# Filling two attention stages with projection chunks, in a two-block transformer kernel on one core

### What does this kernel compute?

```python
h = rms_norm_2(x, g_mix[l])
qa, ka, va, qb, kb, vb, qc, kc, vc = jnp.split(h @ w_in[l], cuts, axis=-1)
...                                   # 6 differential, 4 block and 6 dilated heads of 128
o_a = diff_attention(...)             # two softmaxes per head, then rms_norm_2(o, sub_g) * (1 - lam_init)
o_b = moba_attention(...)
o_c = dilated_attention(...)
x = x + jnp.concatenate([o_a, o_b, o_c], -1) @ w_out[l]
x = x + memory_cross_attention(rms_norm_2(x, g_cross[l]), rms_norm_2(mem, g_mem[l]), w_cq[l], w_ckv[l], w_co[l])
x = x + conv_glu_ffn(rms_norm_2(x, g_ffn[l]), w_up[l], conv_w[l], conv_b[l], w_down[l])

def memory_cross_attention(h, mem_n, w_q, w_kv, w_o):     # 256 memory rows, 4 heads of 128
    q = (h @ w_q).reshape(B, S, N_MEM_HEADS, HEAD_DIM)
    kv = (mem_n @ w_kv).reshape(B, -1, 2, N_MEM_HEADS, HEAD_DIM)
    ...                                                   # plain softmax attention
    return o @ w_o
```

### What was edited?

The memory's norm moves ahead of the second attention (its rows into the projection before, its transposes into the last values block). The eight chunks of the memory keys are taken out of the stage behind `w_out_2` and run one each in steps 0 to 7 of the second attention, behind the scores; ScalarE and VectorE split one chunk at the end of each of these steps. The means of the differential heads run in step 10, their reciprocals and scaling in steps 11 to 13, the high part in step 15, the low part in step 16. Four of the eight query chunks run in steps 0 and 1 of the third attention. Since `acc` then holds the projections, the two attentions have two banks for scores instead of four, and one instead of two for probabilities and for outputs. The weights of the memory keys are loaded ahead of `w_out_2`, the bias later.

```diff
+FILL2 = (1, 1, 1, 1, 1, 1, 1, 1) + (0,) * 10
+FILL3 = (2, 2, 0, 0, 0, 0)
+MEANS = 10
...
-        score = [acc[b][:, k * 512:(k + 1) * 512] for b in range(2) for k in range(2)]
+        wide_banks = dict(score=[acc[b][:, k * 512:(k + 1) * 512] for b in range(2) for k in range(2)], probs=tp, outs=ps)
+        beside_blocks = dict(score=ps, probs=tp[0:1], outs=tp[1:2])
...
+            pool.wait_ge(n_inv, MEM_ROWS + 1)
+            pool.dma_start(bias[:, :, :], diagonals).then_inc(b_in, 16)
...
-        AT = [dict(units=HEADS1, comps=[1] * HEADS1, causal=True, m0=0, u0=0, t=t1),
-              dict(units=N_SELF, comps=comps2, causal=True, m0=M1, u0=HEADS1, t=t2),
-              dict(units=N_MEM_HEADS, comps=[1] * N_MEM_HEADS, causal=False, m0=M1 + M2, u0=HEADS1 + N_SELF, t=t2)]
+        AT = [dict(units=HEADS1, comps=[1] * HEADS1, causal=True, m0=0, u0=0, t=t1, **wide_banks),
+              dict(units=N_SELF, comps=comps2, causal=True, m0=M1, u0=HEADS1, t=t2, **beside_blocks),
+              dict(units=N_MEM_HEADS, comps=[1] * N_MEM_HEADS, causal=False, m0=M1 + M2, u0=HEADS1 + N_SELF, t=t2, **beside_blocks)]
...
-            def attend(a, operands, values, scores_extra=None):
+            def attend(a, operands, values, scores_extra=None, fill=lambda s, half: None):
...
+                            room = len(A["score"])
+                            if m >= room:
+                                pe.wait_ge(s_max, m - room + 1)
...
+                    fill(s, 0)
                     if 1 <= s <= N:
                         u = s - 1
                         pe.wait_ge(p_ready, A["u0"] + u + 1)
-                        if A["u0"] + u >= 2:
-                            pe.wait_ge(pt_copy, A["u0"] + u - 1)
+                        room = len(A["probs"])
+                        if A["u0"] + u >= room:
+                            pe.wait_ge(pt_copy, A["u0"] + u - room + 1)
...
+                    fill(s, 1)
                     if s >= 2:
                         u = s - 2
                         pe.wait_ge(pt_copy, A["u0"] + u + 1)
-                        if A["u0"] + u >= 2:
-                            pe.wait_ge(o_lo, A["u0"] + u - 1)
+                        room = len(A["outs"])
+                        if A["u0"] + u >= room:
+                            pe.wait_ge(o_lo, A["u0"] + u - room + 1)
...
-            with pe.Fori(0, 2) as j:
-                n.enter(j, 16)
-                bl.enter(j, 2)
-                for _ in range(2):
-                    tokens(current)
-                n.leave(2)
-                bl.leave(2)
-            for b in range(2):
-                pe.wait_ge(acc_free[b], bl.n // 2)
-            attend(1, operands2, lambda u: lambda kt: v2[:, kt, V_TILE[u] * P:V_TILE[u] * P + P])
-
-            pe.wait_ge(o_sq, N_DIFF)
-            pe.wait_ge(o_lo, HEADS1 + N_SELF)
-
-            def diff_mean(c):
-
-                if c < N_DIFF // 2:
-                    if c >= 2:
-                        pe.wait_ge(ms_root, 8 + c - 1)
-                    pe.matmul(ps[c % 2][:, :], mean[:, :], qk2[:, N_DIFF + 2 * c:N_DIFF + 2 * c + 2, :].rearrange("p a b -> p (a b)"),
-                              start=True, stop=True).then_inc(ms_mm, 1)
-                if 2 * c == KT - N_DIFF:
-                    pe.wait_ge(rnn_lo, 2)
+            tokens(current)
+            tokens(current)
+
+            def mem_rows(c):
+                if c == 2:
+                    spread_rows()
+
+            tokens(current, before=mem_rows)
+            pe.wait_ge(mem_in, 32)
+            tokens(current, before=beside(mem, lambda g: None))
+
+            km_out, km_n = [], Count()
+
+            def km_blocks(s, half):
+
+                for _ in range(0 if half else FILL2[s]):
+                    c = km_n.n % 4
+                    if c == 0:
+                        km_out.append(take())
+                    if km_n.n == 0:
+                        pe.wait_ge(n_lo, 8 * norms.n)
+                    feature_chunk(km_out[-1], xhl, c)
+                    km_n.n += 1
+                if s == MEANS and not half:
+                    pe.wait_ge(o_sq, N_DIFF)
+                    for g in range(N_DIFF // 2):
+                        if g % 2 == 0:
+                            o = take()
+                        mm = pe.matmul(o[:, g % 2 * 512:g % 2 * 512 + 512], mean[:, :],
+                                       qk2[:, N_DIFF + 2 * g:N_DIFF + 2 * g + 2, :].rearrange("p a b -> p (a b)"),
+                                       start=True, stop=True, skip_group_check=True)
+                        mm.then_inc(ms_mm, 1)
+
+            attend(1, operands2, lambda u: lambda kt: v2[:, kt, V_TILE[u] * P:V_TILE[u] * P + P], None, km_blocks)
 
             def mixed(k):
-                return current((k + N_DIFF) % KT)
-
-            tokens(mixed, before=diff_mean)
-            pe.wait_ge(mem_in, 32)
-            tokens(mixed, before=beside(mem, lambda g: None))
-            tokens(mixed)
-
-            def mem_rows(c):
-                if c == 6:
-                    spread_rows()
-
-            tokens(mixed, before=mem_rows)
+
+                hi, lo = mixed_slots((k + N_DIFF) % KT)
+                return mix2[:, hi, :], mix2[:, lo, :]
+
+            def mixed_ready(c):
+
+                if 2 * c < KT - N_DIFF:
+                    pe.wait_ge(o_lo, HEADS1 + N_DIFF + 2 * c + 2)
+                else:
+                    pe.wait_ge(diff_lo, 1)
+
+            tokens(mixed, before=mixed_ready)
+            for _ in range(3):
+                tokens(mixed)
+
+            tokens(current, before=beside(h, added_before()))
             pe.wait_ge(n_lo, 8 * norms.n)
-
-            features(memhl, beside(h, added_before()))
-
-            def h_rows(c):
-                if c == 6:
-                    spread_rows()
-
-            tokens(lambda k: (memh[:, k, :], meml[:, k, :]), before=h_rows)
-            pe.wait_ge(n_lo, 8 * norms.n)
-            features(xhl)
-            for b in range(2):
-                pe.wait_ge(acc_free[b], (bl.n + 1 - b) // 2)
-            attend(2, lambda u, c: (qc[:, u, :], km[:, u, :]), lambda u: lambda kt: vm[:, kt, u * P:u * P + P])
+            qc_out = [take()]
+            for c in range(4):
+                feature_chunk(qc_out[0], hq, c)
+            spread_rows()
+            qc_n, at_qc = Count(), bl.n
+
+            def qc_block(s, half):
+
+                for _ in range(FILL3[s] // 2):
+                    if qc_n.n == 0:
+                        qc_out.append(take())
+                    feature_chunk(qc_out[1], hq, qc_n.n)
+                    qc_n.n += 1
+
+            def operands3(u, c):
+
+                if u % 2 == 0:
+                    q = at_qc - 1 + u // 2
+                    pe.wait_ge(acc_free[q % 2], q // 2 + 1)
+                return qc[:, u, :], km[:, u, :]
+
+            attend(2, operands3, lambda u: lambda kt: vm[:, kt, u * P:u * P + P], None, qc_block)
...
+            consume(8)
+            act.wait_ge(mem_in, 32)
+            norm_rows(mem, junk_a[:, :])
+            with act.Fori(2, 8) as j:
+                n.enter(j, 8, 2)
                 consume(8)
-                n.leave(7)
-            with act.Fori(0, 4) as j:
+                n.leave(6)
+            with act.Fori(0, 3) as j:
                 n.enter(j, 8)
                 consume(8)
-                n.leave(4)
+                n.leave(3)
+            for g in range(KT // 2):
+                consume(1)
+                act.wait_ge(chunk_used, n.n)
+                norm_part(xh, g)
+            norms.n += 1
...
+                    act.activation(mix2[:, mixed_slots(u)[0], :], bank(AT[1], "outs", u)[:, 0:S], ACT.Copy).then_inc(o_hi, 1)
+
+            def km_blocks(s):
+
+                consume(FILL2[s])
+                if s == MEANS:
+                    bl.n += 2
+                    for g in range(N_DIFF // 2):
+                        act.wait_ge(ms_mm, 8 + g + 1)
+                        act.activation(rst2[:, g, :], acc[bl.n % 2][:, g % 2 * 512:g % 2 * 512 + 512], ACT.Sqrt,
+                                       bias=eps[:, 0:1]).then_inc(ms_root, 1)
+                        if g:
+                            act.wait_ge(ms_root, 8 + g + 1)
+                            act.sem_inc(acc_free[bl.n % 2], 1)
+                            bl.n += 1
+                if s == N_SELF - 1:
+                    act.wait_ge(diff_ready, N_DIFF // 2)
+                    act.activation(mix2[:, N_DIFF:2 * N_DIFF, :], qk2[:, 0:N_DIFF, :], ACT.Copy).then_inc(diff_hi, 1)
+
+            attend(1, out2, km_blocks)
+            consume(32)
             bl.n += 4
-            norm_parts(xh, lambda g: consume(1))
+            norm_parts(hq_h, lambda g: consume(1))
             h_done()
             norm_rows(h, junk_c[:, 0, :])
-            consume(16)
-            bl.n += 5
+            bl.n += 1
+            consume(4)
 
             def out3(u):
                 act.wait_ge(o_mm, HEADS1 + N_SELF + u + 1)
```

(187 more changed lines are left out.)

34 lines of the change are left out of this document (1 added, 33 removed).

### Where does the old version spend its time?

One profiled execution on the slowest core, in us unless ns is written; L12 is line 12 of the kernel. 1 busy time (PEld: TensorE's weight loads), 2 busy tenths in 40 slices (PEclk: granted clock), 3 DMA queues, 4 the chain that ended last, 5 costly groups with the idle time before them and its releaser, 6 DMA issues.

```text
span 2397.2 us, 31362 instructions
## 1 busy us (share of the span) xinstructions
PE 2251.8 (94%) x11443; PEld 1701.1 (71%) x11443; DVE 1340.3 (56%) x1760; ACT 902.1 (38%) x1197; POOL 25.7 (1%) x32
## 2 busy tenths in 40 slices
PE   8999789799999999899999769989999999999997
PEld 7888568544444443678888548867888888878886
DVE  7679845422222223646555566647777777764443
ACT  4465344311111111544333454434434334333332
POOL 1000000100000000000000000000000000000000
PEclk9999999899999999999999889999999999999999
DMA  8655335499999999466556315544665555666663
GB/s 289 188 158 163 106 115 178 176 395 404 407 406 406 405 407 406 122 202 204 185 184 193 105 36 176 181 126 151 187 187 186 184 185 186 187 185 194 193 193 124
DMA packets 301285, 519.26 MB, mean 217 GB/s; under 512 B 24032, under 2 KB 196096, under 8 KB 292224
## 3 DMA queue, kind: packets, MB, share of 16 engines
q1 hardware_dynamic: 298272, 505.51, 62.2%
q0 software_dynamic: 2912, 12.38, 1.5%
HBM read 515.67 MB, written 5.27 MB: 217 GB/s over the span
## 4 chain that ended last, share of the span: by engine, by line
PE 89%; DVE 7%; ACT 2%; issue 1%; DMA 1%; POOL 0%; DVEq 0%; SPq 0%; ACTq 0%; POOLq 0%
PE acc L611 27%; PE acc L631 25%; PE acc L632 13%; PE ps L952 9%; PE acc L974 5%; PE tp L902 3%; PE tp L914 2%; PE tp L915 1%; DVE rst L1838 1%; PE tp L687 1%; DVE e L1702 1%; DVE sneg L1679 1%; PE tp L767 1%; DMA mw<-in_w_expert_up 1%; DVE wlo L1543 1%
## 5 line engine op out<-in xcount | busy, mean ns | idle before, releaser
L631 PE MATMUL acc<-xhl,whi 128*128 128x512 f32 x2496 | 887.6, 400 | 14.4 <-DVE rxp L1595 6.5
L1159 ACT ACTIVATE whi<-raw 128x1024 fp32r<-128x1024 f32 x572 | 587.6, 1055 | 549.0 <-DMA raw<-in_w_in 189.1
L1543 DVE TENSOR_TENSOR wlo<-raw,whi 128x1024 fp32r<-128x1024 f32 x572 | 673.5, 1221 | 209.7 <-ACT whi L1159 206.1
L632 PE MATMUL acc<-xhl,wlo 128*128 128x256 f32 x2496 | 702.1, 281 | 0.0
L631 PEld LDWEIGHTS acc<-xhl,whi 128*128 128x128 f32 x2496 | 471.5, 189 | 132.7 <-DVE rxp L1595 7.2
L632 PEld LDWEIGHTS acc<-xhl,wlo 128*128 128x128 f32 x2496 | 473.9, 190 | 0.1
L611 PE MATMUL acc<-whi,xhl 128*128 128x512 f32 x1248 | 401.4, 398 | 13.2 <-DVE wlo L1543 10.0
L611 PEld LDWEIGHTS acc<-whi,xhl 128*128 128x128 f32 x1248 | 237.3, 190 | 68.1 <-DVE wlo L1543 12.8
L611 PE MATMUL acc<-wlo,xhl 128*128 128x512 f32 x624 | 245.7, 394 | 0.0
L952 PE MATMUL ps<-mw,xg 128*64 128x512 f32 x1024 | 229.8, 595 | 1.8 <-DMA mw<-in_w_expert_up 1.1
L2003 DVE TENSOR_TENSOR h<-tp,h 128x512 f32<-128x512 f32 x128 | 87.9, 690 | 172.5 <-PE tp L915 171.9
(11 more groups left out here) (343 smaller groups left out, 1839.3 us busy)
## 6 DMA issues: line engine op xcount, KB each, us to landing
raw<-in_w_in SPq DMA_DIRECT2D x352, 256.0 KB, 3.0
raw<-in_w_up SPq DMA_DIRECT2D x352, 256.0 KB, 2.9
mw<-in_w_expert_gate SPq DMA_DIRECT2D x128, 512.0 KB, 7.9
mw<-in_w_expert_up SPq DMA_DIRECT2D x128, 512.0 KB, 8.8
mw<-in_w_expert_down SPq DMA_DIRECT2D x64, 1024.0 KB, 11.1
raw<-in_w_down SPq DMA_DIRECT2D x176, 256.0 KB, 3.3
raw<-in_w_out SPq DMA_DIRECT2D x128, 256.0 KB, 3.3
raw<-in_w_ple_gate SPq DMA_DIRECT2D x64, 256.0 KB, 3.7
```

The lines of the kernel that those rows point to most:

```text
L631: pe.matmul(o.rearrange("p (m n) -> p m n", m=2), wh, ahl[:, :, k, :], start=first, stop=False, skip_group_check=True)
L632: return pe.matmul(o[:, S:2 * S], wl, ahl[:, 0, k, :], start=False, stop=last, skip_group_check=True)
L1159: act.activation(whi[:, m % RING, :], raw[:, m % RING, :], ACT.Copy).then_inc(hi_ready, 1)
L1543: dve.tensor_tensor(wlo[:, m % RING, :], raw[:, m % RING, :], whi[:, m % RING, :], ALU.subtract).then_inc(lo_ready, 1)
```

### How long did it take before?

| | before |
|---|---|
| median of 3 runs (lowest to highest) | 2399.51 us (2394.64 to 2400.77) |
| the profiled execution's own time | 2399.04 us |
| span of the profile | 2397.2 us |
| TensorE busy | 2251.8 us, 94% |
| VectorE busy | 1340.3 us, 56% |
| ScalarE busy | 902.1 us, 38% |
| DMA, mean over the span | 217 GB/s |
| mean granted TensorE clock | 0.977 of full |

### What was expected?

TensorE was taken to bound the projections, a loop through VectorE, ScalarE and TensorE the second attention. Keys -23 and +23, norm -8 and +15, third attention even: 7 us slower, 2406 us, range 2389 to 2418.

### What happened to the run time?

The edit cost 0.89% of the run time.

| | before | after |
|---|---|---|
| median (lowest to highest), 9 runs each | 2394.64 us (2384.84 to 2402.86) | 2418.23 us (2408.54 to 2423.07) |
| ratio, 95% interval | | 1.0089 (1.0067 to 1.0111) |
| the profiled execution's own time, span | 2399.04 us, 2397.2 us | 2419.24 us, 2417.4 us |
| TensorE busy | 2251.8 us | 2263.8 us |
| mean granted TensorE clock | 0.977 | 0.969 |

The change costs 0.89%, about 21 us. (2406 us had been forecast against 2399.5; the ratio puts the loss at three times the 7 us forecast, and the median lies just above the range's upper end of 2418.)

The account below looks back on a forecast made before the run.

Parts of the forecast that it names:

- The loop sets the second attention, not TensorE: Second attention: a loop through VectorE, ScalarE and TensorE sets the time, 4.54 us per differential head, 1.37 us waiting for the exponential.
- A split costs 2.3 us a step: End of eight second-attention steps: ScalarE's high part (1.06 us), then VectorE's low part (1.22 us), delay the next maximum; 18 us.
- The keys come out even: Memory keys moved into second attention: about 23 us off TensorE, lost again through 18 us of splits and some 5 us more.
- The norm loses 15 us in the steps and gets 8 back, 7 net: Differential norm inside second attention: serial reciprocals, multiplies, square roots and copy cost some 15 us; about 8 us saved behind it.
- The third attention is even: Third attention: half the queries leave (11.5 us), but four splits and the second row scaling enter its first two steps.
- The other side: Splits overlap maxima, steps grow 1.2 us, TensorE keeps full clock, third attention returns half its queries: 2388 us; chance of faster 0.25.

### Why was the prediction right in its direction and too small?

The main cause of the loss: work of VectorE and ScalarE was put into the steps of the second attention, which are a loop through just these engines, and each such instruction lengthened the step by about its own time. With the norm of the differential heads out of the steps the kernel came down from 1.0089 to 1.0054 of the time before; with the query chunks out of the third attention as well it stayed at 1.0053; with the eight chunk splits out too it was at 1.0011 (0.9991 to 1.0031), so no loss was left that can be told from noise, with the key chunks still in the steps. The norm put into the steps of the kernel before, by itself, cost 0.7% (1.0077 against 1.0007 for the same kernel without it).

The forecast added up 23 us of keys taken off behind the output stage, 23 lost again in the filled steps, 15 lost by the norm in the steps, 8 gained in the output stage and nothing for the third attention: 7 us lost. The same terms in the traces are 22.6 off, 20.4 and 22.9 lost, 8.6 gained and 9.2 lost: 21.3 us, where the times say 21. So two terms were too small in the trace, the norm in the steps by 8 us and the third attention by 9, and the range, 29 us wide, met the outcome only at its upper end.

Point by point:

- **The loop sets the second attention, not TensorE.** Right. Before, a differential head took 4.54 us, and TensorE was busy 38 of the stretch's 68 us. That idle time looked like room for 23 us of memory keys, but with the chunks came splits, which the other two engines had to make within the loop.
- **A split costs 2.3 us a step, since ScalarE's part waits for its output work and VectorE's for ScalarE.** Right: the pitch of the filled differential steps went from 4.54 to 7.27 us, 2.7 us more. With the splits moved out, and the key chunks still in the steps, it was 4.87 us.
- **The keys come out even (23 us off, 23 us on).** Near in the trace, short in the times. In the trace the attention up to the transposes of step 9 grew by 20.4 us against 22.6 us of keys taken out behind it. With the norm and the query chunks put back, so that only the keys and their splits were left in the steps, the kernel was still 0.53% slower (0.38 to 0.68), 12.7 us; the trace of an execution of 2396.8 us, 8 us below that kernel's median, accounts for about 7 of them, counting the 4 us of moved transposes in front of the attention and 3.5 in the third attention. Where the rest lies isn't shown.
- **The norm loses 15 us in the steps and gets 8 back, 7 net.** The mechanism was right and the 15 was too small: from step 9 on the attention grew by 22.9 us, and the output stage gave back 12.6, of which about 4 are transposes of the memory rows that only moved. By the times the norm is worth 8 us (taken out of the changed kernel) to 17 (put into the one before), each good to some 7 to 9 us. The 22.9 us are these. The step behind the square roots is 7.2 us longer, not just the 4.1 of a reciprocal and its multiply, because the next exponential starts only 4.8 us after the first of two table loads, with three square roots between them. The two steps behind that are 5.0 us longer each, 4.1 us by the reciprocal and multiply and about 1 us beside TensorE's lower clock (granted 0.50). The step of the means is 3.4 us longer; the means took 3.7 us in it, begun at 0.50, and 2.7 at full clock where the norm was put into the kernel before. The last two steps, at 0.50 as well, add 2.5. The Trainium skill, "ScalarE: Activation LUTs", section "What ACT_TABLE_LOAD costs", gives 1283 ns for a load and a drain of about 1380 ns with it. The trace agrees on the load, 1.28 us each; a gap as long as the drain isn't to be seen in it, since the exponential starts 1.30 us after the start of its load, and that load 0.16 us after the last square root.
- **The third attention is even.** This step failed in the trace: from the end of the output stage to the first `w_co` product it took 77.2 us after, against 68.0 before (90.6 less 22.6 us of keys). Heads 0 and 1 have the held chunks in their steps, heads 2 and 3 can't start before these are done, and TensorE's order puts the score of head 2 ahead of the value products of heads 0 and 1. So when the chunks are done, everything waits for VectorE's splits and row scaling, and the transposes of heads 0 and 1 lie 10.2 us apart instead of 3.1. The rest takes longer than the whole attention did (22.0 us; before, 19.7 from the last query chunk). TensorE's timeline after (the last two are the transposes of heads 1 and 2), then before:

```profile
1607.29 2.04 PE L778 MATMUL ps<-km,qc 128*128 128x256 f32 x4 [3.16 <-DVE qc L1661]
1610.94 1.11 PE L792 MATMUL tp<-ident,e 128*128 128x128 f32 x4 [1.60 <-DVE e L1769]
1617.07 1.11 PE L792 MATMUL tp<-ident,e 128*128 128x128 f32 x4 [1.60 <-DVE e L1769]
```

```profile
1596.38 0.66 PE L767 MATMUL tp<-ident,e 128*128 128x128 f32 x4 [1.60 <-DVE e L1702]
1600.36 0.66 PE L767 MATMUL tp<-ident,e 128*128 128x128 f32 x4 [1.60 <-DVE e L1702]
```

The 6.1 us between heads 1 and 2, instead of 4.0, are not the chunks' doing. With the norm alone put into the second attention of the kernel before, no chunk stands in the third, and the same two heads lie 6.1 us apart too, their transposes as slow:

```profile
1608.59 1.12 PE L775 MATMUL tp<-ident,e 128*128 128x128 f32 x4 [1.60 <-DVE e L1721]
1614.72 0.66 PE L775 MATMUL tp<-ident,e 128*128 128x128 f32 x4 [1.60 <-DVE e L1721]
```

There the granted clock of the third attention was 0.84; with nothing but the fewer banks it was 1.00, and the two lay 4.0 us apart. So part of the 9.2 us is the clock. Putting the queries back shortened the stretch by 4 to 7 us in two traces, but moved the times of neither kernel (1.0093 against 1.0089, 1.0053 against 1.0054). What the held queries are worth stays open.

- **The other side, 2388 us if the splits overlapped with the maxima.** It did not happen: VectorE takes both in the order of the program, and in a filled step it began the next maximum at 1377.09 us, as the split that had started at 1375.95 ended.
- **Fewer banks** were not weighed in the prediction. The kernel before with nothing changed but the banks measured 1.0007 (0.9985 to 1.0029): no cost to be seen.

What stays open besides: traces are single executions. Between those of the eight kernels the time in front of the second attention differs by up to 6 us, the moved transposes aside, and that behind the third by up to 9, where the kernels do the same work, so shares of the loss of that size are not settled by the times. Nor does any run separate what TensorE's lower clock cost from what the order of the instructions cost.

### What carries over to other kernels?

Here, idle time of TensorE inside a software pipeline was room for TensorE's work alone; the work that fed the filler (a split, a scaling, a square root) stood in the order of the engines that close the loop, and was paid about in full there. Before moving work into a step, write down the loop's engines in order and add the filler's instructions on each of them, waits between them and a change of ScalarE's table and back included. Prepare the filler's operands ahead of the loop instead: with the splits outside, the same 2.8 us chunk lengthened a 4.54 us step by 0.3 us. Then look at what the preparation delays: that kernel was level with the one before (1.0011), not faster, because its attention was still 16.4 us longer, 8.7 of them ahead of the first transposes, where TensorE waited 5.9 us for the first chunk's operands.

### What did the runs show of the hardware that was not expected?

TensorE's clock fell where the steps got longer, although TensorE had more to do in the stretch as a whole. After, the granted clock was 0.51 and 0.56, nearly the lower of its two levels (1.2 of 2.4 GHz), in the steps that wait for the last splits and for the reciprocals, where TensorE was busy 8.1 of 14 and 16.2 of 30 us:

```profile
1398.00:1412.00 14.00, 8.11 (x29) 6.12 (x28) 6.26 (x19) 5.20 (x15) 0.00 (x0) 0.51 0.00 1
...
1431.00:1461.00 30.00, 16.15 (x52) 12.35 (x51) 16.06 (x34) 8.76 (x25) 0.00 (x0) 0.56 0.00 0
```

The third attention, which ran at full clock before, had 0.69 in its last 22 us after (both by the view of busy times, before and after):

```profile
1587.00:1607.00 20.00, 10.19 (x51) 7.21 (x49) 9.58 (x34) 8.75 (x25) 0.00 (x0) 1.00 0.11 37
```

```profile
1604.00:1626.00 22.00, 12.15 (x38) 8.12 (x36) 8.37 (x25) 5.90 (x16) 0.00 (x0) 0.69 0.08 26
```

The same instructions ran at either level: with the fewer banks alone the third attention had 1.00, and with the norm added in the second attention, nothing in the third, 0.84 and 2.3 us more from its first score to the first `w_co` product. In such a loop slower transposes and products are part of the pitch: at the lower level the transposes of the second attention took 0.90 instead of 0.55 us for three.
